# Compressed keys stored beside the window keys, scored with the diagonal block

### What is the reference?

```python
def block(qb):
    t0 = qb * Q_BLOCK
    tpos = t0 + jnp.arange(Q_BLOCK)
    ...
    mask_c = (cmp_end[None, :] <= tpos[:, None])[:, None, None, :]
    p_c = masked_softmax(jnp.einsum('tghd,cgd->tghc', qg, kc), mask_c)
    o_c = jnp.einsum('tghc,cgd->tghd', p_c.astype(vc.dtype), vc)
    ...
    p_s = masked_softmax(s_s, mask_s).reshape(Q_BLOCK, G, HPG, top_k, SEL_BLOCK)
    o_s = jnp.einsum('tghkp,tgkpd->tghd', p_s.astype(vg.dtype), vg)
    ...
    mask_w = ((kpos[None, :] <= tpos[:, None]) & (kpos[None, :] > tpos[:, None] - WINDOW) &
              (kpos[None, :] >= 0))[:, None, None, :]
    p_w = masked_softmax(jnp.einsum('tghd,wgd->tghw', qg, kw), mask_w)
    o_w = jnp.einsum('tghw,wgd->tghd', p_w.astype(vw.dtype), vw)
    o = gb[..., 0:1] * o_c + gb[..., 1:2] * o_s + gb[..., 2:3] * o_w
```

### What was edited?

- The window keys get a tile k_w of their own. For each group and key block it holds 64 columns in front of the 128 window keys. GpSimd copies into the last of these 64 columns the compressed keys that the query block of the same number can see: 8 for block 0, up to 64 for block 7 (seen_cmp).
- A window head scores the seen compressed keys and its diagonal block by one pair of products, and one product adds the mask to both; this mask spans the last 10 compressed columns and the diagonal block. The other window blocks get a pair of products of their own in the second bank, and the mask of the window's edge as before.
- Maxima, exponentials, scaling, transposes and splits of the compressed part work on the seen keys alone, and the products with the compressed values on as many rows. The diagonal block stands first in a window part, so key_block names the values of each block.
- The ring of probabilities has 63 x 128 columns in place of 66 x 128, part_cols counts the seen keys alone, and NSA_ORDER follows from both. VectorE takes the two banks of the compressed keys and values together and frees them together.

```diff
-P_COLS = 66 * P
+NEAR = CMP_LEN // CMP_STRIDE + P // CMP_STRIDE
+BANK_B = HALF - P
+P_COLS = 63 * P
...
+def seen_cmp(i):
+
+    return (i + 1) * P // CMP_STRIDE
+
+
 def part_cols(s):
 
-    _, _, br, _, n = part_of(s)
-    return n * P + DH * br
+    _, i, br, _, n = part_of(s)
+    return n * P + seen_cmp(i) * br
+
+
+def key_block(s, a):
+
+    _, i, br, first, _ = part_of(s)
+    if br == 0:
+        return first + a
+    return i if a == 0 else first + a - 1
...
-        k_a = [at(f"k_a{br}", FREE + 8 * br * KB, [P, G, SEQ], FP32R) for br in range(2)]
-        v_hl = at("v_hl", FREE + 16 * KB, [P, 2, TT, G, 2 * DH], FP32R)
-        q_st = [at(f"q_st{u}", FREE + (32 + 4 * u) * KB, [P, 2, GH, P], FP32R) for u in range(2)]
+        k_a = at("k_a", FREE, [P, G, SEQ], FP32R)
+        k_w = at("k_w", FREE + 8 * KB, [P, G, TT, DH + P], FP32R)
+        v_hl = at("v_hl", FREE + 20 * KB, [P, 2, TT, G, 2 * DH], FP32R)
...
-        kc_a = at("kc_a", o, [P, G, DH], FP32R)
-        vc_hl = at("vc_hl", o + 512, [DH, G, 2 * DH], FP32R)
-        mask_diag = at("mask_diag", o + 1536, [P, P], FP32R)
-        mask_edge = at("mask_edge", o + 2048, [P, P], FP32R)
-        mask_cmp = at("mask_cmp", o + 2560, [P, TT, DH], FP32R)
+        vc_hl = at("vc_hl", o, [DH, G, 2 * DH], FP32R)
+        mask_near = at("mask_near", o + 1024, [P, NEAR + P], FP32R)
+        mask_edge = at("mask_edge", o + 1600, [P, P], FP32R)
+        q_st = [at(f"q_st{u}", (FREE + 36 * KB, o + 2336)[u], [P, 2, GH, P], FP32R) for u in range(2)]
...
+        def keys_at(br, part, g, c):
+
+            if br == 0:
+                return k_a[rows(part), g, c * HALF:c * HALF + HALF]
+            return k_w[rows(part), g, 4 * c:4 * c + 4, DH:]
+
+        def scores_at(j):
+            return (FIRST_BANK + 2 * j) % 4 * HALF + BANK_B * part_of(j // GH)[2]
+
+        def key_half(src, br):
+            return src.rearrange("p (b k) -> p b k", k=P) if br else src
...
+            sel(out=mask_src[:, 0:NEAR], in_=mask_src[:, 0:NEAR], compare_op=ALU.is_ge, fill=NEG,
+                          base=1, pattern=[[-CMP_STRIDE, NEAR]], channel_multiplier=1).then_inc(
                               pool_chain.sem, pool_chain.up())
...
+            pool.tensor_copy(mask_near[:, :], mask_src[:, :]).then_inc(masks_ready.sem, masks_ready.up())
+            pool.tensor_copy(mask_edge[:, :], mask_sq[:, :]).then_inc(masks_ready.sem, masks_ready.up())
...
+            pool.wait_ge(t("kc_ready").sem, G)
+            for i in range(TT):
+                w = seen_cmp(i)
+                pool.tensor_copy(k_w[:, :, i, DH - w:DH], kc_a[:, :, 0:w]).then_inc(
+                    t("kc_spread").sem, t("kc_spread").up())
...
-                    row = probs[:, P_AT[j] + n:P_AT[j] + n + DH]
+                    row = probs[:, P_AT[j] + n:P_AT[j] + n + seen_cmp(i)]
...
+                    if br == 1:
+                        pe.wait_ge(t("kc_spread").sem, TT)
                 n = blocks * P
                 qa, qb = q_st[job % 2][:, 0, hd, :], q_st[job % 2][:, 1, hd, :]
                 bank = (FIRST_BANK + 2 * j) % 4
-                for c in range(0, n, HALF):
-                    m = min(HALF, n - c)
-                    o = ps[:, bank + c // HALF, 0:m]
-                    at_key = first * P + c
-                    masks = []
-                    if c <= n - P < c + HALF:
-                        masks.append((n - P - c, mask_diag))
-                    if br == 1 and i >= WT and c == 0:
-                        masks.append((0, mask_edge))
-                    mm(o, qa, k_a[br][:, g, at_key:at_key + m], start=True, stop=False)
-                    last = mm(o, qb, k_a[br][:, g, at_key:at_key + m], start=False, stop=not masks)
-                    for z, (a, mask) in enumerate(masks):
-                        last = mm(ps[:, bank + c // HALF, a:a + P], ident_r[:, :], mask[:, :],
-                                  start=False, stop=z == len(masks) - 1)
-                if br == 1:
-                    o = ps[:, bank + 1, P:P + DH]
-                    mm(o, qa, kc_a[:, g, :], start=True, stop=False)
-                    mm(o, qb, kc_a[:, g, :], start=False, stop=False)
-                    last = mm(o, ident_r[:, :], mask_cmp[:, i, :], start=False, stop=True)
+                if br == 0:
+                    for c in range(0, n, HALF):
+                        m = min(HALF, n - c)
+                        o = ps[:, bank + c // HALF, 0:m]
+                        masked = c <= n - P < c + HALF
+                        mm(o, qa, k_a[:, g, c:c + m], start=True, stop=False)
+                        last = mm(o, qb, k_a[:, g, c:c + m], start=False, stop=not masked)
+                    last = mm(ps[:, bank + (n - P) // HALF, (n - P) % HALF:(n - P) % HALF + P], ident_r[:, :],
+                              mask_near[:, NEAR:], start=False, stop=True)
+                else:
+                    w, near = seen_cmp(i), min(NEAR, seen_cmp(i))
+                    o, keys = ps[:, bank, BANK_B - w:HALF], k_w[:, g, i, DH - w:]
+                    mm(o, qa, keys, start=True, stop=False)
+                    mm(o, qb, keys, start=False, stop=False)
+                    last = mm(ps[:, bank, BANK_B - near:HALF], ident_r[:, :], mask_near[:, NEAR - near:],
+                              start=False, stop=True)
+                    if blocks > 1:
+                        o = ps[:, bank + 1, 0:n - P].rearrange("p (b k) -> p b k", k=P)
+                        keys = k_w[:, g, first:i, DH:]
+                        mm(o, qa, keys, start=True, stop=False)
+                        last = mm(o, qb, keys, start=False, stop=i < WT)
+                    if i >= WT:
+                        last = mm(ps[:, bank + 1, 0:P], ident_r[:, :], mask_edge[:, :], start=False, stop=True)
                 last.then_inc(head_scored.sem, head_scored.up())
...
-                    width = P if a < n else DH
+                    width = P if a < n else seen_cmp(part_of(s)[1])
...
-                    v, e = v_hl[:, br, first + a, g, :], P
+                    v, e = v_hl[:, br, key_block(s, a), g, :], P
                 else:
-                    v, e = vc_hl[:, g, :], DH
+                    e = seen_cmp(i)
+                    v = vc_hl[0:e, g, :]
...
-                flat = ps_flat[:, (FIRST_BANK + 2 * j) % 4 * HALF:((FIRST_BANK + 2 * j) % 4 + 2) * HALF]
-                ins = f(probs[:, P_AT[j]:P_AT[j] + n], flat[:, 0:n], ACT.Exp, bias=nsa_shift[:, j % 8, br:br + 1],
-                        accum_out=nsa_sums[:, j % 8, br:br + 1])
+                scores, w = scores_at(j), seen_cmp(i)
+                ins = f(probs[:, P_AT[j]:P_AT[j] + n], ps_flat[:, scores:scores + n], ACT.Exp,
+                        bias=nsa_shift[:, j % 8, br:br + 1], accum_out=nsa_sums[:, j % 8, br:br + 1])
                 if br == 1:
-                    ins = f(probs[:, P_AT[j] + n:P_AT[j] + n + DH], flat[:, 5 * P:5 * P + DH], ACT.Exp,
+                    ins = f(probs[:, P_AT[j] + n:P_AT[j] + n + w], ps_flat[:, scores - w:scores], ACT.Exp,
                             bias=nsa_shift[:, j % 8, 0:1], accum_out=nsa_sums[:, j % 8, 0:1])
                 ins.then_inc(head_exped.sem, head_exped.up())
...
-                ins = dve.tensor_reduce(nsa_shift[:, j % 8, br:br + 1], flat[:, 0:n], AX.X, ALU.max, negate=True)
+                ins = dve.tensor_reduce(nsa_shift[:, j % 8, br:br + 1], ps_flat[:, scores:scores + n], AX.X, ALU.max,
+                                        negate=True)
                 if br == 1:
-                    ins = dve.tensor_reduce(nsa_shift[:, j % 8, 0:1], flat[:, 5 * P:5 * P + DH], AX.X, ALU.max,
-                                            negate=True)
+                    ins = dve.tensor_reduce(nsa_shift[:, j % 8, 0:1], ps_flat[:, scores - seen_cmp(i):scores], AX.X,
+                                            ALU.max, negate=True)
                 ins.then_inc(head_shifted.sem, head_shifted.up())
```

More of the change, by code:

```diff
@@ L387, in build @@
         o = FREE + 76 * KB
-        kc_a = at("kc_a", o, [P, G, DH], FP32R)
-        vc_hl = at("vc_hl", o + 512, [DH, G, 2 * DH], FP32R)
-        mask_diag = at("mask_diag", o + 1536, [P, P], FP32R)
-        mask_edge = at("mask_edge", o + 2048, [P, P], FP32R)
-        mask_cmp = at("mask_cmp", o + 2560, [P, TT, DH], FP32R)
[L393 to L397, removed]
+        vc_hl = at("vc_hl", o, [DH, G, 2 * DH], FP32R)
+        mask_near = at("mask_near", o + 1024, [P, NEAR + P], FP32R)
+        mask_edge = at("mask_edge", o + 1600, [P, P], FP32R)
+        keep_cmp = at("keep_cmp", o + 2112, [P, 1])
+        nsa_shift = at("nsa_shift", o + 2144, [P, 8, 2])
+        nsa_sums = at("nsa_sums", o + 2208, [P, 8, 2])
+        nsa_inv = at("nsa_inv", o + 2272, [P, 8, 2])
+        q_st = [at(f"q_st{u}", (FREE + 36 * KB, o + 2336)[u], [P, 2, GH, P], FP32R) for u in range(2)]
+        r = o + 2336 + 4 * KB
         o_half = at("o_half", r, [P, GH, DH])
@@ L400, in build @@
```

(49 more changed lines are left out.)

### What did one profiled run look like?

One profiled execution on the slowest core, in us unless ns is written; L12 is line 12 of the kernel. 1 busy time (PEld: TensorE's weight loads), 2 busy tenths in 40 slices (PEclk: granted clock), 3 DMA queues, 4 the chain that ended last, 5 costly groups with the idle time before them and its releaser, 6 DMA issues.

```text
span 1742.3 us, 23240 instructions
## 1 busy us (share of the span) xinstructions
PE 1682.1 (97%) x8496; PEld 1406.2 (81%) x8496; DVE 1229.0 (71%) x1654; ACT 729.4 (42%) x1367; POOL 881.1 (51%) x671
## 2 busy tenths in 40 slices
PE   7998899998999999999999999999999999999997
PEld 6886788887788888889888787878888888877886
DVE  6764578776777877546554535878888878789965
ACT  5113577876233134115332314343444444443444
POOL 3342345443422421430412544379988788779841
PEclk9999899999999999999999999999999999999999
DMA  5230111110111113224201142234543454685332
GB/s 197 68 103 25 49 33 29 34 29 25 45 41 37 59 38 109 97 97 159 84 25 36 49 145 86 78 121 164 188 157 127 139 167 148 246 297 174 126 124 97
DMA packets 80334, 176.51 MB, mean 101 GB/s; under 512 B 7836, under 2 KB 24412, under 8 KB 80096
## 3 DMA queue, kind: packets, MB, share of 16 engines
q1 hardware_dynamic: 67944, 135.71, 23.5%
q10 hardware_dynamic: 12280, 39.34, 6.0%
HBM read 136.21 MB, written 38.81 MB: 100 GB/s over the span
## 4 chain that ended last, share of the span: by engine, by line
PE 56%; DVE 15%; POOL 12%; ACT 8%; issue 8%; DMA 1%; ACTq 0%; SPq 0%; POOLq 0%; DVEq 0%
PE ps L1066 13%; PE ps L1070 13%; PE ps L1069 13%; DVE x_t L2845 4%; PE ps L1260 3%; POOL sum_s L977 2%; ACT x_t L2086 2%; PE ps L1342 2%; POOL w_lo L971 2%; POOL w_lo L1027 2%; PE ps L1231 2%; PE ps L1281 2%; PE ps L1282 1%; DVE x_t L2874 1%; PE ps L1232 1%
## 5 line engine op out<-in xcount | busy, mean ns | idle before, releaser
L1066 PE MATMUL ps<-h_hi,w_hi 128*128 128x512 f32 x1060 | 418.3, 395 | 8.1 <-POOL h_lo L955 3.2
L1069 PE MATMUL ps<-h_lo,w_hi 128*128 128x512 f32 x1060 | 413.9, 390 | 0.0
L1070 PE MATMUL ps<-h_hi,w_lo 128*128 128x512 f32 x1060 | 413.8, 390 | 0.0
L882 POOL TENSOR_TENSOR w_hi<-w_raw,ones 128x1024 fp32r<-128x1024 f32 x52 | 109.3, 2101 | 516.3 <-PE ps L1066 433.5
L1066 PEld LDWEIGHTS ps<-h_hi,w_hi 128*128 128x128 f32 x1060 | 199.5, 188 | 57.4 <-ACT p_sum L2055 8.5
L1070 PEld LDWEIGHTS ps<-h_hi,w_lo 128*128 128x128 f32 x1060 | 199.5, 188 | 42.2
L1069 PEld LDWEIGHTS ps<-h_lo,w_hi 128*128 128x128 f32 x1060 | 199.6, 188 | 39.6
L915 POOL TENSOR_SCALAR probs<-probs,nsa_inv,gate_sig 128x640 f32<-128x640 f32 (+7 forms) x128 | 100.3, 783 | 178.6 <-DVE nsa_inv L2462 178.6
L2845 DVE SCALAR_TENSOR_TENSOR x_t<-ps,par,x_t 128x1023 f32<-128x1023 f32 x84 | 107.7, 1282 | 72.7 <-ACT x_t L2086 71.2
L2258 DVE TENSOR_TENSOR pt_lo<-ps,pt_hi 128x512 fp32r<-128x512 f32 (+1 forms) x148 | 101.7, 688 | 59.3 <-ACT pt_hi L1796 57.4
L887 POOL TENSOR_TENSOR w_lo<-w_raw,w_hi 128x1024 fp32r<-128x1024 f32 x52 | 139.6, 2685 | 4.0
(11 more groups left out here) (385 smaller groups left out, 4199.6 us busy)
## 6 DMA issues: line engine op xcount, KB each, us to landing
w_raw<-in_w_tiles SPq DMA_DIRECT2D x109, 512.0 KB, 3.4
w_raw<-in_w_tiles SPq DMA_DIRECT2D x55, 256.0 KB, 3.0
s_new<-in_w_tiles SPq DMA_DIRECT2D x44, 256.0 KB, 4.2
z_dram<-x_t ACTq DMA_DIRECT2D x21, 512.0 KB, 2.9
b<-z_dram SPq DMA_DIRECT2D x33, 256.0 KB, 3.8
q_st<-q_dram SPq DMA_DIRECT2D x64, 128.0 KB, 2.9
x_dram<-x_t ACTq DMA_DIRECT2D x14, 512.0 KB, 2.6
t_dram<-t_new ACTq DMA_DIRECT2D x22, 256.0 KB, 5.0
```

The costliest lines, as they stand in the source:

```text
L882: pool.tensor_tensor(w_hi[s][:, :], w_raw[s][:, :], ones[:, :].to_broadcast([P, KT * P]), ALU.mult).then_inc(w_hi_made.sem, w_hi_made.up())
L1066: ins = mm(out_ap, whi, x_hi, start=first, stop=False)
L1069: mm(out_ap, whi, x_lo, start=False, stop=False)
L1070: return mm(out_ap, wlo, x_hi, start=False, stop=last)
```

### How fast was the old version?

| | |
|---|---|
| time before, median of 3 runs | 1747.2 us (1742.52 to 1748.35) |
| span of the profiled execution | 1742.3 us |
| busy in it: TensorE products, weight loads | 1682.1 us (97%), 1406.2 us (81%) |
| VectorE, ScalarE, GpSimd | 1229.0 us (71%), 729.4 us (42%), 881.1 us (51%) |
| mean granted clock of TensorE | 0.987 |
| attention scores and blocks | from about 138 us to 446 us |

### Faster or slower?

Run time went up by 0.51%.

The changed kernel takes 1753.2 us (median of 5 runs, 1751.8 to 1756.1), the kernel before 1746.6 us beside it: a ratio of 1.0051, 95% interval 1.0039 to 1.0062. It is slower by half a per cent, 9 us by the ratio; 1725 us was forecast.

The account below looks back on a forecast made before the run. The prediction took TensorE to bound the sparse-attention stage. Savings of 23, 6 and 8 us summed to 37 us of TensorE time, of which six tenths, 22 us, would reach the end: 1725 us, range 1711 to 1740.

Parts of the forecast that it names:

- TensorE bounds the stage; products are removed from it: Sparse-attention stage: TensorE busy 39.3 of 40 us from 240 to 280 us; three compressed-key products per window head go, 52.7 us.
- The sum is 37 us of TensorE time: Window heads: savings of 23 us in query blocks 4 to 7, 6 us in block 0, 8 us in blocks 1 to 3.
- Six tenths of it reach the end: Attention stage: of 37 us saved on TensorE, 22 us shorten the kernel, as ScalarE and VectorE work hardly shrinks.
- The order changes and the engines wait on each other, up to 1755 us: Scores and transposes: changed order adds waits and lowers TensorE's clock, eating the gain, near 1755 us; chance of slower 0.05.
- The copies on GpSimd lie in its idle time: Before the first window head: GpSimd's eight small copies of the compressed keys fit in its idle time.
- Behind the stage the same: After the attention stage: the kernel is bound by TensorE products, which start earlier by the same amount, 22 us.

### Why was the prediction wrong?

Forecast were 1725 us, 22 us less than before; measured were 1753.2 us, about 9 us more. The main cause of the outcome: all engines follow one list of scores of coming heads and transposes of finished ones, and that list is computed from the widths of the heads' probabilities. The change altered these widths, and the new order costs 21 us, more than the 12 us that the saved products bring. With the whole change in place and only the old widths in that count the kernel took 1732.7 us, ratio 0.9930 to the kernel before; as changed it takes 1753.2 us, ratio 1.0051. The kernel before, with nothing but the count for its order changed in the same way, took 1765.9 us, ratio 1.0129.

- **TensorE bounds the stage; products are removed from it.** Right only as long as the order is kept: then the products and narrower operations bring 12 us (9 to 15 by the interval). In the changed kernel TensorE is busy 32 to 34 of 40 us from 320 to 440 us, before 37 to 39, and no engine bounds the stage there.
- **The sum is 37 us of TensorE time.** Mis-sized by a factor of about two. The sum took recorded durations (253 to 285 ns) as prices, but products overlap: three of 64 columns start at 303.50, 303.58 and 303.69 us and the next work at 303.81 us, 0.31 us for all and not 0.82 us. A head of query blocks 4 to 7, from its first start to the next work, went from 1.17 to 0.86 us, so 32 of them save 10 us and not 23. The 8 heads of block 0 went from 0.59 to 0.29 us (2 us and not 6), and the 24 of blocks 1 to 3 save 0.08 to 0.14 us each (3 us and not 8). The sum is then about 15 us. Issuing one 64-column product more in each window head of the kernel before cost 7.6 us, 0.12 us each. The Trainium skill says in "Perfetto Trace Analysis", section "Identifying the Most-Contended Engine", that the busy share of matmuls is no good measure of how close TensorE is to its limit, because they are pipelined. The trace agrees that duration and cost differ, with 0.28 us of duration at 0.11 us of distance.
- **Six tenths of it reach the end.** With the order kept 12 of about 15 us did, eight tenths (six tenths to all of it by the interval). The fault was in the 37 us: the 22 us forecast are more than the re-priced sum holds.
- **The order changes and the engines wait on each other, up to 1755 us.** This is the step that failed and turned the sign: the sum took nothing for it. It was named as the strongest way to the other side, with the right mechanism and, at 1755 us, within 2 us of the result, but slower had one chance in twenty and same another. That its number came so close is luck, as it was not added up from anything. The order is plain code, and could have been worked out for both kernels from the diff: at the end of the changed one stand runs of 5, 6, 3 and 9 scores and of 8, 6 and 21 transposes; before, no run of scores behind the start is longer than 4 and the last runs of transposes are 6 and 11.
- **The copies on GpSimd lie in its idle time.** Right: the eight copies take 1.55 us in all from 131.92 us on, with the first scores at about 138 us, and GpSimd is busy 5.8 of the 18 us between 120 and 138 us.
- **Behind the stage the same.** Right: 1293 us from the end of the stage to the end of the kernel, against 1294 us.

How the order costs time. In a run of scores each head needs its maximum on VectorE and its exponentials on ScalarE before its two PSUM banks (there are two pairs of them for scores, used in turn) are free again, and TensorE has nothing to put between. The timeline of the changed kernel from 395 us:

```profile
395.17 0.23 PE L1268 MATMUL ps<-k_w,q_st 128*128 128x144 f32 x1
...
396.13 0.27 PE L1276 MATMUL ps<-k_w,q_st 128*128 128x128 f32 x1
...
396.73 0.47 ACT L1815 ACTIVATE probs<-ps,nsa_shift 128x256 f32<-128x256 f32 x1 [1.23 <-DVE nsa_shift L2496]
...
397.60 0.19 PEld L1268 LDWEIGHTS ps<-k_w,q_st 128*128 128x128 f32 x1 [1.34 <-ACT probs L1818]
397.60 0.33 PE L1268 MATMUL ps<-k_w,q_st 128*128 128x144 f32 x1 [1.20 <-ACT probs L1818]
...
398.69 0.33 PEld L1270 LDWEIGHTS ps<-mask_near,ident_r 128*128 128x128 f32 x1
...
400.61 0.63 PE L1262 MATMUL ps<-k_a,q_st 128*128 128x512 f32 x1
...
401.03 0.63 PE L1261 MATMUL ps<-k_a,q_st 128*128 128x512 f32 x1
...
401.46 0.63 PE L1262 MATMUL ps<-k_a,q_st 128*128 128x512 f32 x1
```

Two heads of 256 columns are scored within a microsecond, and the third waits 1.2 us for the first one's exponentials. TensorE's products are busy 0.40 us in each of the two microseconds from 396 to 398 us. The work right behind the wait still runs at the full clock, with weight loads of 0.19 us; half a microsecond later they take 0.33 us, and products of 512 columns follow each other at 0.43 us, where in the kernel before they did so at 0.24 us (302.64 and 302.88 us). TensorE has fallen to its lower clock: it was granted at 1.00 from 397 to 398 us, at 0.55 from 398 to 399 us and at 0.50 from there to 404 us.

The runs arise because the distance between what is scored and what is transposed has outgrown the buffer of probabilities: by the code it would grow to about 8450 columns (the 2560 it starts with and 368 more for each of 16 jobs), the buffer holds 8064, and a head that finds no room is scored only after a whole part (four heads) has been emptied. Worked out from the code, the full buffer forces 46 transposes ahead of a score, before the change 15. The other side is worse: with the same change and a distance that stays short (3100 to 4800 columns at the start of most parts, mostly one or two heads ahead) TensorE waited 42 us for probabilities that were not finished and the kernel took 1776.0 us. With 5100 to 5900 columns at the start of most parts it took 1731.8 us. How the runs turn into the whole of the loss, wait by wait, is argued from this timeline and the totals of waits; that the order costs it is shown.

The clock follows. Over the stage, 138 to 480 us, it was granted at 0.96 on average before, at 0.94 in the changed kernel, at 0.91 in the one of 1776.0 us and at 0.98 in the one of 1731.8 us. It has two levels, 1.2 and 2.4 GHz; a mean of 0.94 is 12% of the time at the lower one. The Trainium skill, "TensorE: Matmul & The Clock Gate", section "HAM oscillation — how this bites in real kernels", describes a kernel whose wait for a transfer brings TensorE's clock down, so that the work behind the wait starts slow. The trace agrees in part: here the clock fell after a wait for exponentials, and only 0.5 us after the work had begun again, with weight loads of 0.19 us first and 0.33 us then.

An estimate of the shares, with the whole change in place and the new order against the old one: the stage ends 26 us later (461.2 against 434.7 us), TensorE's products waited 43 and 32 us for other engines, and a clock of 0.94 against 0.97 over 342 us is about 20 us more at the lower level, which costs about 10 us at most. For the kernel before with the narrow counting against the kernel before, the stage ends 19 us later, the waits went from 24 to 37 us and the clock from 0.96 to 0.94, which is 7 us at most. In both pairs the two together come near the loss (21 of 26 us, 20 of 19 us), the waits with the larger part and the clock with up to four tenths. How much of the clock's part the waits brought about was not separated, and stays open.

### What carries over to other kernels?

When an order of work is computed from sizes, a change of a size changes the order: print both orders and compare runs, distance and buffer fill before pricing a single instruction. Price TensorE's products by the distance from start to start in the timeline, not by their mean duration. A distance between producer and consumer can be too short or too long. Here a steady one of 5100 to 5900 columns in a buffer of 8064 (1731.8 us) and one that grows from 3100 to 6900 (1732.7 us) did equally well, and others in between were not tried. A rule that counts the two sides differently moves the distance silently.

### What did the runs show of the hardware that was not expected?

- At the full clock a product of 64 columns gives way to the next after 0.08 to 0.11 us (0.12 us when priced by doubling), and so does one of 128, 138 or 168 columns, while the record gives it 0.24 to 0.28 us. Between these widths narrowing a product saved next to nothing; merging products did. A product of 512 columns gives way after 0.23 us at the full clock, with a record of 0.39 us.
- Exponentials of 16 and of 64 columns cost nearly the same, 0.27 and 0.31 us, so narrowing the compressed part gave ScalarE little.
- A shortage and an excess of distance end in the same picture, less work on every engine and a lower clock; the list of waits tells them apart (with too short a distance TensorE waits on GpSimd, 42 us; with too long a one ScalarE waits on VectorE's maxima, 59 us in place of 39 us before).
